# A weight ring of two blocks and a row ring of fifteen slots in a streaming encoder layer

**Profiler page.** The page is one execution under the profiler, slowest core; times in us unless marked ns, Lnnn a source line. Parts: engine busy times, 40 slices in busy tenths (PEclk is TensorE's granted clock), DMA queues, the critical chain, the costliest instruction groups (busy, mean ns, idle before and its releaser), DMA issues.

```text
span 2055.7 us, 18923 instructions
## 1 busy us (share of the span) xinstructions
PE 1589.4 (77%) x6567; PEld 652.6 (32%) x6567; DVE 1245.7 (61%) x3166; ACT 261.1 (13%) x577; POOL 1228.8 (60%) x1308
## 2 busy tenths in 40 slices
PE   8887878987688887796798776769978766666676
PEld 4673334461234452232244440214525100000000
DVE  2329876569966477648464579895345974544430
ACT  2311012100122101011121010102100000000000
POOL 1015546756677645567657657766565677777773
PEclk9689978997789988898899896978889776666679
DMA  7448999999999999999999999999899999999998
GB/s 291 177 174 299 410 347 402 409 409 409 368 409 410 409 409 406 410 410 409 411 348 410 395 409 409 405 401 400 326 412 408 409 401 409 410 410 409 409 409 322
DMA packets 223280, 785.90 MB, mean 382 GB/s; under 512 B 26865, under 2 KB 32881, under 8 KB 222033
## 3 DMA queue, kind: packets, MB, share of 16 engines
q0 software_dynamic: 187424, 689.66, 84.8%
q1 hardware_dynamic: 34032, 92.38, 11.7%
q10 hardware_dynamic: 1728, 2.65, 0.3%
HBM read 777.40 MB, written 7.19 MB: 382 GB/s over the span
## 4 chain that ended last, share of the span: by engine, by line
DMA 32%; PE 29%; DVE 18%; POOL 13%; issue 6%; ACT 2%; SPq 0%; DVEq 0%; ACTq 0%; POOLq 0%
DMA rows<-in_v,pair_idx 22%; DMA rows<-in_u,eidx 8%; DVE rows L1599 7%; PE acc L967 7%; POOL rows L625 6%; POOL rows L615 6%; PE F L667 5%; PE F L896 3%; PE F L862 2%; PE F L825 2%; PE F L786 1%; PE acc L650 1%; DMA wblk<-in_w_q 1%; DMA work<-in_x_t 1%; DVE work L1538 1%
## 5 line engine op out<-in xcount | busy, mean ns | idle before, releaser
L1599 DVE CUSTOM_DVE_ANT_0 rows<-rows,xps 128x1024 f32<-128x1024 f32 x640 | 766.7, 1219 | 471.7 <-DMA rows<-in_u,eidx 469.4
L967 PE MATMUL acc<-rows,spread_w 128*32 128x512 f32 x2560 | 791.6, 744 | 326.2 <-DMA rows<-in_v,pair_idx 325.5
L615 POOL DMA_INDIRECT rows<-in_u,eidx x640 | 607.5, 949 | 363.5 <-DVE dots L1599 156.1
L625 POOL DMA_INDIRECT rows<-in_v,pair_idx x640 | 606.6, 948 | 340.2 <-PE acc L967 185.4
L967 PEld LDWEIGHTS acc<-rows,spread_w 128*32 128x32 f32 x2560 | 112.2, 119 | 890.3 <-DMA rows<-in_v,pair_idx 743.9
L667 PE MATMUL F<-wblk,work 128*128 128x512 f32 (+1 forms) x384 | 161.7, 575 | 22.0 <-ACT work L1065 13.4
L896 PE MATMUL F<-work,wblk 128*128 128x128 f32 x1056 | 138.3, 290 | 17.6 <-DMA wblk<-in_w_q 14.7
L896 PEld LDWEIGHTS F<-work,wblk 128*128 128x128 f32 x1056 | 129.6, 202 | 47.2 <-issue 27.7
L667 PEld LDWEIGHTS F<-wblk,work 128*128 128x128 f32 x384 | 71.1, 206 | 112.8 <-issue 78.8
L1599 DVE DVE_READ_ACCUMULATOR2_ANT dots<- 128x1 f32 x640 | 52.8, 82 | 0.0
L597 POOL DMA_DIRECT2D rows<-in_w_q x14 | 7.3, 529 | 75.6 <-ACT hbuf L1043 75.6
(11 more groups left out here) (262 smaller groups left out, 1414.2 us busy)
## 6 DMA issues: line engine op xcount, KB each, us to landing
wblk<-in_w_q SPq DMA_DIRECT2D x66, 512.0 KB, 7.5
wblk<-in_w_in SPq DMA_DIRECT2D x40, 512.0 KB, 6.8
rows<-in_u,eidx POOLq DMA_INDIRECT x640, 12.7
rows<-in_v,pair_idx POOLq DMA_INDIRECT x640, 13.0
rows<-in_w_in POOLq DMA_DIRECT2D x4, 2048.0 KB, 11.7
wblk<-in_w_o SPq DMA_DIRECT2D x15, 512.0 KB, 14.3
rows<-in_w_q POOLq DMA_DIRECT2D x14, 512.0 KB, 8.2
work<-proj_d SPq DMA_DIRECT2D x2, 1296.0 KB, 10.4
```

The lines of the kernel that those rows point to most:

```text
L615: nc.gpsimd.indirect_dma_start(row_slot[u_place(n) % SLOTS], None, a["u"], bass.IndirectOffsetOnAxis(eidx[:, t % 2, pick:pick + 1], 0)).th ...
L625: nc.gpsimd.indirect_dma_start(row_slot[v_place(n) % SLOTS], None, a["v"], bass.IndirectOffsetOnAxis(pair_idx[:, t % 2, item:item + 1], 0) ...
L967: last = mm(acc[lo:lo + ROPE, 512 * c:512 * c + 512], spread_w[:, g % 2, at:at + ROPE], row_slot[v_place(q) % SLOTS][:, 512 * c:512 * c + ...
L1599: v.tensor_tensor_reduce(row_slot[at % SLOTS], row_slot[at % SLOTS], xps[:, :], 1.0, 0.0, ALU.mult, ALU.add, dots[:, g % 2, k:k + 1]).then ...
```

**Timings so far.**

- time, median of 3 runs: 2049.15 us (2049.02 to 2049.36)
- profiled execution: time, span: 2057.48 us, 2055.7 us
- busy: PE, DVE, ACT, POOL: 1589.4, 1245.7, 261.1, 1228.8 us
- moved over the span: 785.90 MB, 382 GB/s
- queue of the gathers (q0): 689.66 MB
- queue of the weights (q1): 92.38 MB
- chain that ended last: DMA 32%, PE 29%, DVE 18%, POOL 13%

**Reference program.**

```python
h = x + mixer_output(ret_o, gate, mla_lat, gn_w, w_uv, w_o)      # [ret ; mla] @ w_o
h = h + peer_ffn(rms_norm(h, ln2_w), w_q, sub_keys, u_tab, v_tab)
y = rms_norm(h, lnf_w)

def peer_ffn(xn, ...):
    q = (xb @ w_q).reshape(blk, PEER_HEADS, 2, PEER_DK // 2)     # 1024 -> 2048
    s = jnp.einsum('thpd,hpnd->thpn', q, sub_keys)
    ...                                                          # top 16 of pairs: expert, g
    u = jnp.take(u_tab, expert, axis=0)
    a = jax.nn.gelu(jnp.einsum('td,thkd->thk', xb, u), approximate=False) * g
    v = jnp.take(v_tab, expert, axis=0)
    return jnp.einsum('thk,thkd->td', a, v)
```

**Modification.**

`SLOTS`, the number of row slots, becomes 15, and with it `HELD`, the number of `w_q` blocks that tile 0 takes from the row ring: 15 of 16. `WB`, the number of weight blocks, becomes 2. The load of block n waits for the use of block n - `WB`, and the gather of place p for the use of place p - `SLOTS`. The residual input `x_all` of a tile is loaded after `WB` weight blocks of the tile, so after two.

```diff
-SLOTS = 14
+SLOTS = 15
 KEPT = 5
 HELD = SLOTS
...
         rows = sb("rows", [P, SLOTS, D_MODEL])
         spread_w = sb("spread_w", [P, 2, ITEMS * ROPE])
-        WB = 3
+        WB = 2
         wblk = sb("wblk", [P, WB, D_MODEL])
```

**Forecast.** From about 300 us on the prediction took transfers to bound the kernel. It summed +1.5 us (third w_o block), +4.5 us (w_in blocks) and -5 us (fifteenth slot) to +1 us: 2050 us, no change, range 2040 to 2061 us.

**Effect.** The kernel now needs 2.8% more time.

The changed kernel takes 2104.76 us, median of 9 runs (2098.32 to 2114.42). Its ratio to the kernel before is 1.0281, 95% interval 1.026 to 1.0302: 2.8% slower, outside the range that was given. A profiled execution can lie some us beside the median: the one of before took 2057.48 us (median 2049.15), the one of after 2113.32 us. So stretches are compared by the traces, totals by the medians.

What follows compares the result with a forecast made beforehand.

Steps and rivals of the forecast that it cites:

- the fifteenth row slot: In larger and small traffic dips, it lets one more 512 KB row be fetched, 1.28 us each: about 5 us gained.
- the dips of the traffic: Stretches after 300 us below 399 to 411 GB/s, row ring full while VectorE and TensorE did other work; four larger.
- 0.6 us a block: Tile 0's w_in blocks: added cost with two weight blocks, landing in some 5 us; 4 to 5 us over seven.
- a pair of 11.0 us: Two w_in blocks in tile 0: one transfer of 7.33 plus one block of 3.71 us, instead of 7.4 us.
- nine blocks that run back to back from 228 us: Tile 0's w_in blocks where the shorter weight ring costs; seven of them priced, 4 to 5 us in all.
- The third w_o block: Tile 0, before the first gather: asked for later, landing at least 3.8 us against 2.4 us covered, about 1.5 us added.
- Where transfers bind, waiting for weights costs little: From about 300 us on: landed rows cover TensorE's waits for weights, so no cost was counted there.
- The strongest way to slower: Tile 0's w_in: landing stays at 7.3 us, seven blocks lose 1.8 us each, 13 us, about 2059 us; slower had 0.34.

**Why the prediction was wrong.**

The main cause: with two weight blocks a load can be asked for only one block ahead, a 512 KB load lands in about 7 us beside the gathers, and TensorE uses a block up in 3.6 us (w_in) or 2 us (w_q). So TensorE waits for every second block; in tile 0 its matmuls waited 29.9 us for w_in where they had waited 1.8, and tile 1 began 38 us later. VectorE stood 30.7 us for the end of that projection (7.9 before), and GpSimd, which waited for VectorE's dot products to free slots, asked for no row for 33.9 us (12.6 before). With two blocks and the old 14 slots the kernel took 2108.43 us, as slow as the full change (2104.76 us); with three blocks of memory but the waits of a ring of two in tile 0 alone it took 2084.78 us, 35.8 us above the kernel before. Tile 0 is the larger part: of the 56 us of the full change 38 stood at the start of tile 1 and 51 at the start of tile 2, after tile 1's queries.

- **The gain may have been of the right size.** The prediction took 5 us for the fifteenth row slot. Taking one slot away with three weight blocks cost 6.2 us by the medians (ratio 1.0024, interval 1.0008 to 1.004). From 14 to 15 slots, at two weight blocks, the medians differ by 3.7 us, which the intervals don't resolve. That the dips of the traffic got shallower, the reason given, was not measured.
- **The landing was taken to shrink, and did not.** The prediction had a load land in 5 us once fewer blocks were in flight, and so 0.6 us a block. The landing in tile 0 kept a median of 7.0 us (6.8 before), with one or no other weight block in flight. It is long beside the traffic of gathered rows: loads with no gathered row in flight landed in 3.7 to 3.8 us, in the kernel before and in the one that loads late in tile 0 alone. A pair of w_in blocks took 12.8 to 13.5 us, where two blocks took 7.4; that is some 3 us a block and not 0.6. The prediction had written down a pair of 11.0 us and then put it aside for the shorter landing.
- **The stretch was taken too short.** The prediction counted nine blocks that run back to back from 228 us, and a price for seven. But the loads were on the chain through the whole projection: eight landings between 185 and 293 us, and 125.5 us from the first to the last w_in matmul instead of 97.0. Of that, the matmuls' waits for loads grew by 28 us and the time of the twenty large blocks by 13 us (76.1 to 89.4 us). Some 13 us came back: a wait of 7.8 us for VectorE's choice of experts was covered, ScalarE's evictions were waited for 3 us less, and the short last block ran 1.8 us faster.
- **The clock was left out.** The 13 us go with the granted clock. Behind seven of the eight waits for w_in in the changed kernel it stood at 0.53 to 0.71 over the block, near the level of 1.2 GHz for all or part of it, and the block took 5.2 to 6.7 us; the blocks that followed ran at 1.00, the level of 2.4 GHz, in 3.6 us. The kernel before had such a block too, 6.1 us at 0.56 behind a wait of 7.8 us. The Trainium skill, "TensorE: Matmul & The Clock Gate", Part 1, has the two states of 1.2 GHz for an idle and 2.4 GHz for a busy array, and its section on oscillation puts such falls down to waits for transfers; this trace agrees, with 0.56 and 1.00 in neighbouring blocks. In the kernel with late loads in tile 0 alone, work added to TensorE before eight of the blocks brought the blocks back to 3.6 us and the start of tile 1 forward by 8.4 us, but the total only from 2084.78 to 2082.9 us. So the clock's share is shown for the blocks and not for the end.
- **The third w_o block** was to cost 1.5 us, from the shortest landing of 3.8 us. The load landed in 6.71 us and not 3.8: TensorE stood 5.1 us, the block behind it ran at a granted clock of 0.50, and `w_o` took 23.9 us and not 16.9, so 7 us in place of 1.5. At that moment the row ring's own loads of w_q were in flight; the landing of 3.8 us was that of a w_in load at 157.7 us, beside which no row was loaded. The shortest landing of a stretch was not that of the moment.
- **"Where transfers bind, waiting for weights costs little" was the premise that hid the rest.** With the later waits in tile 1 alone the kernel lost 14.8 us, in tiles 2 to 4 alone 25 us (interval 13 to 35). In tile 2's queries the traffic fell from 409 to 373 GB/s: while TensorE waits for w_q in the order of its program it adds no rows, and GpSimd's waits for the slots that TensorE frees grew from 9.8 to 24.3 us. The cover is incomplete, but it is not nothing: those queries took a stretch of 85 us and not 63, and tile 3 began only 5.9 us later.
- The strongest way to slower that was named, a landing that stays at 7.3 us, was the right mechanism; with seven blocks it came to 2059 us, 46 us short. Its place in tile 0 was right; its extent, the clock and the later tiles were not in it.

**What to carry to other kernels.**

The depth of a weight ring must cover the landing at the load of that moment: landing time over the time that a block is used, plus one, here 7 over 3.6 plus one, so three. For w_q, 7 over 2 plus one, it would be four or five, an estimate that no run here tests; with three blocks TensorE did wait for w_q in tile 1 (10.4 us, where it is 32.3 with two). A full set of DMA engines does not make a wait of TensorE free, if an in-order engine that must free the slots for the next transfers stands behind that wait. Trading one buffer for another, price both with the traces' landings beside the traffic that will run, and look for the stretches in which nothing else is in flight on the chain.

**What was not expected of the hardware.**

A load of 512 KB landed in 6.3 to 7.7 us beside gathered rows, whether or not another weight block was in flight, and in 3.7 us without them, in the kernel that loads late in tile 0 alone. The Trainium skill, "DMA: Bandwidth & Descriptors", section "Queues, rings and completion order", has each DMA engine take turns between the queues that have work. Half of the 409 GB/s would bring 512 KB in about 2.6 us, an estimate by that page's rule; the measured landing is over twice that, so the turns alone don't give it, and no run here separates the rest.

In the kernel that loads late in tile 0 alone, each wait of 2.8 to 4.4 us for w_in was followed by a block that took 5.2 to 6.7 us and not 3.6. The length of the wait alone does not say so: with two weight blocks and 14 slots a block ran in 5.4 us at a clock of 0.68 behind a wait of 2.0 us, and the next but one in 3.6 us at 1.00 behind a wait of 3.4 us.

```profile
242.30:247.70 5.40, 5.37 (x9) 2.34 (x10) 5.26 (x15) 0.00 (x0) 3.29 (x4) 0.68 0.98 350
254.80:258.40 3.60, 3.60 (x8) 1.33 (x8) 3.60 (x8) 0.23 (x1) 2.69 (x4) 1.00 1.03 417
```

What decides between the two stays open.
